# Column tiles of a short request: batches of twelve weight units in place of eight, twenty raw buffers in place of sixteen, three tiles for the last norm in place of four

## The chip, the cores and the metric

The kernel runs on one core of one Trainium2 chip. The time is what the device needs for one execution, in microseconds. Below, TensorE is PE (its weight loads are listed apart, as PEld), VectorE is DVE, ScalarE is ACT, GpSimd is POOL and SyncE is SP.

## What is computed

One layer of a bidirectional encoder is applied to two groups with the same weights: a prompt of 256 tokens and a sample of 1024 tokens, 1024 wide. Attention with several window dilations and gated MLP groups are mixed, a norm follows, then a mixture of 16 experts in which each expert chooses its tokens (32 of the prompt, 128 of the sample), and a last norm. What the change touches is the experts and the last norm:

```python
def expert(args):
    xe, wg, wu, wd = args                       # (cap, 1024), (1024, 2816), (1024, 2816), (2816, 1024)
    return (jax.nn.silu(xe @ wg) * (xe @ wu)) @ wd
ys = lax.map(expert, (xs, w_gate, w_up, w_down))
ys = ys * gates[..., None]
out = jnp.zeros_like(xt).at[idx.reshape(-1)].add(ys.reshape(-1, D))
...
x = layer_norm(DEEPNORM_ALPHA * x + ffn, ln2_g[l], ln2_b[l])
```

## The kernel before

The weights of an expert come as 66 units of 128 x 1024 float32 (512 KB each): 44 for gate and up (units 0 to 43, gate and up in turn), in five column chunks of 512 with eight units each and a sixth of 256 with four, and 22 for the down projection (units 44 to 65). SyncE loads each unit into one of 16 raw buffers (`RING`). ScalarE copies it into a high part (L913), VectorE subtracts this from the raw one to get the low part (`low`, L959); six slots (`SPLIT`) hold such pairs, and ScalarE may fill a slot again once TensorE has done the unit six before it. TensorE multiplies the 128 sample rows with each unit in six matmuls of 512 columns (`gate_up`, L640 to L642; `down`, L681); this is called a long matmul here.

The short request (32 prompt rows per expert) uses the raw units directly, in float32. As it has only 32 rows, four matmuls work side by side in four column tiles of the array (`short_gate_up`, L657; `short_down`, L694). This is done in batches: after the units in `BATCH_ENDS`, TensorE works off all units since the last batch, nine batches per expert. The end of a batch counts `s_raw` up by one. Only then may SyncE load over those raw buffers, so the batch's units stay in the ring until then. The ring is filled at the start of the experts; all later loads wait for the batch that frees their buffers.

The hidden values of a chunk are made like this: `silu` on ScalarE (L860) and `hidden` on VectorE (L1194) six and seven units after the chunk's end; for the short request `silu_short` (L867) and `hidden_short` (L1199) seven and eight units after it. TensorE then turns both in `hidden_transposes` (L669, L670) after the unit in `TURN_AT`, for which it waits for `s_mul` and `s_mul_p`. Six and seven units later ScalarE and VectorE split the turned tile (`hidden_high`, `hidden_low`). The gate and up banks rotate, and a chunk's first unit waits for the split of an earlier one. After unit 55 the sample rows of the next expert are turned (`xs_transposes`, L617, L622). The sum of an expert is scaled by ScalarE and added to rows in HBM by GpSimd's indirect transfers; GpSimd also gathers the rows of the expert after next.

The last norm of ten tiles of 128 tokens (all but what expert 15 adds) runs beside the last expert, on a ring of `FIN_RING` tiles called `fin`. For tile i, counted in units of expert 15: `final_stats` on VectorE at unit 20 + 4i (L1213, L1215), the rstd on GpSimd (L1344, L1345, L1353), `normalise` on ScalarE at unit 24 + 4i (L898), the gain on GpSimd (L1355), `final_bias` on VectorE at unit 28 + 4i (L1220), `store` from ScalarE's queue at unit 31 + 4i (L903). GpSimd fetches the first `FIN_RING` tiles up front; each further one inside its loop, after the gain of tile i and the store of tile i - 2:

```python
for i in range(TILES):
    ...
    nc.gpsimd.tensor_tensor(t, t, ln2_g, ALU.mult).then_inc(s_gain, 1)
    if 2 <= i < TILES - FIN_RING + 2:
        pool.wait_ge(s_out[(i - 2) % FIN_RING], 16 * ((i - 2) // FIN_RING + 1))
        fetch(i - 2 + FIN_RING)
```

All orders are written out by hand: each engine's program is one list, and what follows on an engine waits for what stands before it.

Of the kernel before, what the change touches and what calls it, by code (L numbers as in the profile page):

```python
# [8 lines left out]
F32R = mybir.dt.float32r  # L9
U32 = mybir.dt.uint32  # L10
# [5 lines left out]
P = 128  # L16
D = 1024
# [8 lines left out]
EXPERTS, FF = 16, 2816  # L26
FT = FF // P
# [10 lines left out]
CHUNK = 512  # L38
# [1 line left out]
NC = len(CHUNKS)  # L40
GU_UNITS = 44
UNITS = GU_UNITS + FT
RING = 16
SPLIT = 6
W_COLS = 256
UW = 1024
QUARTER = 256
FIN_RING = 4


def chunk_of(u):
# [5 lines left out]

BATCH_ENDS = [7, 15, 23, 31, 39, 43, 51, 59, 65]  # L60
NB = len(BATCH_ENDS)
FIRST_OF_BATCH = {end - (end - ([-1] + BATCH_ENDS)[i]) + 1: i for i, end in enumerate(BATCH_ENDS)}
CHUNK_END = [8 * c + 7 for c in range(NC - 1)] + [GU_UNITS - 1]

TURN_AT = [8 * c + 15 for c in range(NC - 2)] + [47, 51]
XS_TURN_AT = 55

FIN_AT = range(20, 60, 4)
# [19 lines left out]
def build(nc, a, outs):  # L88
# [10 lines left out]
    with ExitStack() as ctx:  # L99
# [63 lines left out]
        top_val, top_idx, top_idf = top[:, 0, :], top[:, 1, :].bitcast(U32), top[:, 2, :]  # L163
        aff = place("aff", 18944, 2, P)
        aff_e = place("aff_exp", 19872, 2, EXPERTS)
        gates = place("gates", 19904, 2, EXPERTS)
        idx = place("idx", 19952, 3, EXPERTS)[:, :, :].bitcast(U32)
        sm = place("softmax_small", 20032, 4)
        smx, ssum = sm[:, 0:2], sm[:, 2:4]

# [1 line left out]
        w_parts = place("w_parts", 20480, 2, SPLIT, UW, dt=F32R)  # L172
        xs_parts = place("xs_parts", 32768, 2, KT, CAP_S, dt=F32R)
        xs_short = place("xs_short", 50368, KT, P)
        h_parts = place("h_parts", 35328, 2, FT, CAP_S, dt=F32R)
        h_short = place("h_short", 40960, FT, CAP_P)
        sg = place("silu_gate", 41664, 2, CHUNK)
        hid = place("hidden", 42688, 2, CHUNK)
        sg_p = place("silu_gate_short", 43712, 2, P)
        hid_p = place("hidden_short", 43968, 2, P)  # L180
        xs = place("xs", 44736, D)
        xs_p = place("xs_prompt", 45760, D)
        ys = place("ys", 46784, D)
# [2 lines left out]
        ln2_g, ln2_b = ln2[:, 0, :], ln2[:, 1, :]  # L186
        rows_p = place("last_rows_short", 50112, QUARTER)

        fin = [place(f"fin{i}", at, D) for i, at in enumerate((16384, 17408, 18432, 51392))]
        fin_stats = place("fin_stats", 19840, 2, 6)  # L190
        idx_four = place("idx_four", 20064, 4)[:, :].bitcast(U32)
        out_idx = place("out_idx", 20048, 2)[:, :].bitcast(U32)
        nmr = place("minus_mean_rstd", 52832, TILES)
        id4 = place("quarter_rows", 17408, P)
        second = place("second_half", 17536, 2, CAP_S)
# [134 lines left out]
        @block.sync  # L330
        def _(sp):
            def load_win(n):
                if n >= 2:
                    sp.wait_ge(s_wl, n - 1)
                c = WUNITS[n][2]
                sp.dma_start(win_raw[:, n % 2], w_in[:, c:c + W_COLS].rearrange("(k p) f -> p k f", p=P)).then_inc(s_win[n % 2], 16)

            load_win(0)
            for t in range(TILES):
                sp.dma_start(x_rows[:, t], token_rows(a["x_prompt"], a["x_sample"], t)).then_inc(s_x[t], 16)  # L340
                if t == 5:
                    load_win(1)
            sp.dma_start(gln_g, a["gmlp_ln_g"][0:1, :].to_broadcast([P, AW])).then_inc(s_const, 16)
            sp.dma_start(gln_b, a["gmlp_ln_b"][0:1, :].to_broadcast([P, AW])).then_inc(s_const, 16)

            sp.wait_ge(s_job, x_jobs[7] + 1)
            sp.dma_start(rel_rows[0:N_BUCKETS + 1, :], a["rel_rows"]).then_inc(s_rel_in, 16)
            sp.dma_start(ws_rows, a["gmlp_w_s"][0].rearrange("g p q -> p g q")).then_inc(s_rows, 16)
            sp.dma_start(v_bias, a["b_in"][0:1, 2 * AW:3 * AW].to_broadcast([P, AW])).then_inc(s_const, 16)
            sp.dma_start(b_qk, a["b_in"][0, 0:2 * AW].rearrange("(e p) -> p e", p=P),  # L350
                         allow_slow_non_contiguous=True).then_inc(s_bs, 16)
            sp.dma_start(b_s, a["gmlp_b_s"][0].rearrange("g p -> p g"),
                         allow_slow_non_contiguous=True).then_inc(s_bs, 16)
            load_win(2)
            sp.wait_ge(s_free["dve"], freed[rel_jobs[-1]])
            sp.dma_start(rel_d[:, :], rel_bias[0:HEADS, :]).then_inc(s_rel_out, 16)
            for n in range(3, len(WUNITS)):
                load_win(n)

            sp.wait_ge(s_job, len(jobs))  # L360
            sp.wait_ge(s_rel_out, 16)

            def load_relT(h):
                if h >= 2:
                    sp.wait_ge(s_scored, 10 * (h - 1))
                src = bass.AP(tensor=rel_d.tensor, offset=h * REL, ap=[[1, P], [1, BIAS_W]])
                sp.dma_start(relT[:, h % 2, :], src).then_inc(s_relT[h % 2], 16)

            load_relT(0)
            load_relT(1)  # L370
            for i, name in enumerate(("ln1_g", "ln1_b")):
                sp.dma_start(ln1[:, i, :], a[name][0:1, :].to_broadcast([P, D])).then_inc(s_ln1, 16)
            sp.dma_start(wr, a["w_router"][0].rearrange("(k p) e -> p k e", p=P)).then_inc(s_ln1, 16)

            def load_x(t):
                if t >= 2:
                    sp.wait_ge(s_res, t - 1)
                sp.dma_start(x_again[:, t % 2], token_rows(a["x_prompt"], a["x_sample"], t)).then_inc(s_xa[t % 2], 16)

            for h in range(2, HEADS):  # L380
                load_relT(h)
            sp.wait_ge(s_sl, len(LOW_STEPS) * HEADS)
            sp.dma_start(wout[:, :, :], w_out.rearrange("(k p) f -> p k f", p=P)).then_inc(s_wout, 16)
            sp.wait_ge(s_qk, NU)
            load_x(0)
            load_x(1)
            for t in range(TILES):
                if t + 2 < TILES:
                    load_x(t + 2)
                sp.wait_ge(s_x1, t + 1)  # L390
                sp.dma_start(x1_d[t * P:(t + 1) * P, :], x1[:, t % 2]).then_inc(s_x1st[t % 2], 16)
                sp.wait_ge(s_ax1, t + 1)
                sp.dma_start(acc_d[t * P:(t + 1) * P, :], ax1[:, t % 2]).then_inc(s_x1st[t % 2], 16)

            for i in range(2):
                sp.wait_ge(s_x1st[i], 32 * (TILES // 2))
            for u in range(RING):
                if u == 12:
                    sp.wait_ge(s_x1T, TILES)
                if u == 14:  # L400
                    sp.wait_ge(s_log, TILES)
                sp.dma_start(unit_dst(u), unit_src(0, u)).then_inc(s_unit_in[u], 16)
            for i, name in enumerate(("ln2_g", "ln2_b")):
                sp.dma_start(ln2[:, i, :], a[name][0:1, :].to_broadcast([P, D])).then_inc(s_ln2, 16)


            for n in range(RING, EXPERTS * UNITS):
                e, u = divmod(n - RING, UNITS)
                if u in FIRST_OF_BATCH:

                    sp.wait_ge(s_raw, e * NB + FIRST_OF_BATCH[u] + 1)
                sp.dma_start(unit_dst(n), unit_src(n // UNITS, n % UNITS)).then_inc(s_unit_in[n % RING], 16)
# [3 lines left out]
        def _(pe):  # L416
# [227 lines left out]

            def short_gate_up(e, end):

                first = BATCH_ENDS[BATCH_ENDS.index(end) - 1] + 1 if end > 7 else 0
                for u in range(first, end + 1, 2):
                    c, ks, _ = chunk_of(u)
                    n, slot = CHUNKS[c][1], (e * UNITS + u) % RING  # L650
                    if ks[0] == 0 and c == 1 and e:
                        pe.wait_ge(s_ys, e)
                    elif ks[0] == 0 and c != 1 and e * NC + c >= 2:
                        pe.wait_ge(s_mul_p, e * NC + c - 1 if c else e * NC)
                    for i, k in enumerate(ks):
                        for g in range(4):
                            last = nc.tensor.matmul(psum[32 * g:32 * g + 32, short_bank(e, c), 0:n // 2].rearrange("p (j f) -> p j f", j=2),  # L657
                                                    xs_short[:, k, e % 4 * CAP_P:(e % 4 + 1) * CAP_P],
                                                    raw[:, slot:slot + 2, i * n + g * (n // 4):i * n + (g + 1) * (n // 4)],
                                                    start=k == 0, stop=k == KT - 1)  # L660
                last.then_inc(s_raw, 1)
# [58 lines left out]
        def _(act):  # L720
# [140 lines left out]

            def silu_short(e, c):
                n4 = CHUNKS[c][1] // 4
                act.wait_ge(s_raw, e * NB + BATCH_ENDS.index(CHUNK_END[c]) + 1)
                if e * NC + c >= 2:
                    act.wait_ge(s_mul_p, e * NC + c - 1)
                nc.scalar.activation(sg_p[:, c % 2, 0:n4], psum[:, short_bank(e, c), 0:n4], ACT.Silu).then_inc(s_silu_p, 1)  # L867
# [39 lines left out]
            for e in range(EXPERTS):  # L907
                for u in range(UNITS):
# [4 lines left out]
                    nc.scalar.copy(w_parts[:, HI, n % SPLIT, :], raw[:, n % RING, :]).then_inc(s_hi, 1)  # L913
                    if u - 6 in CHUNK_END:
                        silu(e, CHUNK_END.index(u - 6))
                    if u - 7 in CHUNK_END:
                        silu_short(e, CHUNK_END.index(u - 7))
                    if u - 6 in TURN_AT:
                        hidden_high(e, TURN_AT.index(u - 6))
                    if u == 5 and e:  # L920
# [13 lines left out]
        def _(dve):  # L934
# [287 lines left out]
            for e in range(EXPERTS):  # L1222
                if e == 0:
                    xs_low(0)
                for u in range(UNITS):
# [2 lines left out]
                    low(w_parts[:, LO, n % SPLIT, :], raw[:, n % RING, :], w_parts[:, HI, n % SPLIT, :]).then_inc(s_lo, 1)  # L1228
                    if u - 7 in CHUNK_END:
                        hidden(e, CHUNK_END.index(u - 7))  # L1230
                    if u - 8 in CHUNK_END:
                        hidden_short(e, CHUNK_END.index(u - 8))
                    if u - 7 in TURN_AT:
                        hidden_low(e, TURN_AT.index(u - 7))
                    if u == XS_TURN_AT + 8 and e < EXPERTS - 1:
# [154 lines left out]
```

## Time and profile before

| | us |
|---|---|
| median of three runs | 2869.34 |
| lowest, highest | 2867.61, 2870.3 |
| the profiled execution | 2870.11 |
| its span in the profile | 2868.1 |

| engine | busy us | share of the span |
|---|---|---|
| TensorE, matmuls | 2750.5 | 96% |
| TensorE, weight loads | 2206.9 | 77% |
| VectorE | 1822.9 | 64% |
| ScalarE | 1571.4 | 55% |
| GpSimd | 186.0 | 6% |

The experts run from about 815 us to 2850 us; an expert in the middle takes 126 us. The ends of matmuls are modelled and overlap the next start, so distances are best read from start to start. Matmuls in float32 of the short request have two records each, so a batch of eight gate and up units has 64. A duration of VectorE is a little longer than the distance to its next start. In the list of waits the engine and line that waited stand first, then what ended the wait.

### The profile page before, as it was taken

To read this page: it belongs to the slowest core of one execution; us is meant where nothing else is said; L and a number is where in the kernel's file an instruction comes from. 1 tells how busy PE (TensorE), PEld (TensorE's weight loads), DVE (VectorE), ACT (ScalarE), POOL (GpSimd) and SP (SyncE) were. 2 spreads that over 40 slices of the span, in tenths; PEclk is the share of its full clock that TensorE was granted. 3 is DMA by queue.
4 is the path that set the end of the run, shared out by engine and by line. 5 is a ranking of instruction groups with operands and counts; after the bars stand their busy time and mean duration, and the time that the engine had idled before them with its cause. 6 is when DMAs were issued, how large, how long until landed. Compare 5 with 4: busy or idle time off the path is not lost.

```text
span 2868.1 us, 50679 instructions
## 1 busy us (share of the span) xinstructions
PE 2750.5 (96%) x21293; PEld 2206.9 (77%) x21293; DVE 1822.9 (64%) x2258; ACT 1571.4 (55%) x1998; POOL 186.0 (6%) x155
## 2 busy tenths in 40 slices
PE   8999999999469999999999999999999999999996
PEld 8998798978357777777777777777777777777774
DVE  4431356554666666676676767667676767676688
ACT  3202477732156666666666666666666666666653
POOL 0100000000000000000000000000000000000054
PEclk9999999999789999999999999999999999999998
DMA  5000110112447878888787878778787877878795
GB/s 178 30 30 15 44 43 29 73 72 100 181 140 264 296 286 278 295 298 283 277 295 274 287 283 312 269 281 291 276 294 272 312 270 278 293 276 293 282 335 197
DMA packets 293024, 636.93 MB, mean 222 GB/s; under 512 B 22356, under 2 KB 68308, under 8 KB 292756
## 3 DMA queue, kind: packets, MB, share of 16 engines
q1 hardware_dynamic: 282140, 601.05, 57.8%
q0 software_dynamic: 9024, 26.87, 3.4%
q10 hardware_dynamic: 1632, 5.77, 0.5%
q8 instruction: 168, 2.75, 0.4%
q14 instruction: 60, 0.48, 0.0%
HBM read 607.34 MB, written 26.28 MB: 221 GB/s over the span
## 4 chain that ended last, share of the span: by engine, by line
PE 90%; DVE 5%; issue 1%; DMA 1%; ACT 1%; POOL 1%; SPq 0%; ACTq 0%; DVEq 0%; POOLq 0%
PE banks L681 16%; PE banks L436 12%; PE banks L640 12%; PE banks L641 11%; PE banks L642 11%; PE banks L657 11%; PE banks L694 5%; PE banks L538 4%; PE banks L527 2%; PE banks L669 1%; PE banks L518 1%; PE banks L519 1%; DVE w_parts L959 1%; PE banks L485 1%; DMA fin<-acc_rows 1%
## 5 line engine op out<-in xcount | busy, mean ns | idle before, releaser
L959 DVE TENSOR_TENSOR w_parts<-raw_units,w_parts 128x1024 fp32r<-128x1024 f32 x1056 | 1282.2, 1233 | 594.5 <-ACT w_parts L913 556.6
L913 ACT CAST w_parts<-raw_units 128x1024 fp32r<-128x1024 f32 x1056 | 1106.5, 1052 | 736.2 <-PE banks L642 370.6
L640 PE MATMUL banks<-w_parts,xs_parts 128*128 128x512 f32 (+1 forms) x1536 | 583.4, 380 | 8.3 <-DVE w_parts L959 8.3
L642 PE MATMUL banks<-w_parts,xs_parts 128*128 128x512 f32 (+1 forms) x1536 | 573.0, 373 | 0.0
L641 PE MATMUL banks<-w_parts,xs_parts 128*128 128x512 f32 (+1 forms) x1536 | 573.0, 373 | 0.0
L681 PE MATMUL banks<-w_parts,h_parts 128*128 128x512 f32 x2112 | 506.3, 396 | 5.9 <-DVE h_parts L959 4.0
L681 PEld LDWEIGHTS banks<-w_parts,h_parts 128*128 128x128 f32 x2112 | 392.6, 189 | 103.1 <-issue 17.0
L640 PEld LDWEIGHTS banks<-w_parts,xs_parts 128*128 128x128 f32 x1536 | 290.2, 189 | 97.1 <-issue 42.6
L642 PEld LDWEIGHTS banks<-w_parts,xs_parts 128*128 128x128 f32 x1536 | 290.2, 189 | 51.3
L641 PEld LDWEIGHTS banks<-w_parts,xs_parts 128*128 128x128 f32 x1536 | 290.5, 189 | 47.9
L657 PE MATMUL banks<-raw_units,xs_short 128*32 128x256 f32 (+1 forms) x6144 | 324.1, 363 | 0.0
L657 PEld LDWEIGHTS banks<-raw_units,xs_short 128*32 128x32 f32 x6144 | 185.0, 110 | 114.8 <-issue 16.4
L436 PE MATMUL banks<-win_parts,x_parts 128*128 128x256 f32 x1440 | 175.2, 284 | 0.0
L436 PEld LDWEIGHTS banks<-win_parts,x_parts 128*128 128x128 f32 x1440 | 173.4, 192 | 0.0
L694 PE MATMUL banks<-raw_units,h_short 128*32 128x256 f32 x2816 | 161.9, 381 | 0.0
L1324 POOL DMA_INDIRECT acc_rows<-ys,idx x15 | 31.1, 2073 | 1725.9 <-ACT ys_prompt L894 1725.9
L1051 DVE CUSTOM_DVE_ANT_0 scored<-banks,relT 128x1024 f32<-128x1024 f32 (+1 forms) x80 | 85.1, 1064 | 88.8 <-PE banks L519 88.5
L694 PEld LDWEIGHTS banks<-raw_units,h_short 128*32 128x32 f32 x2816 | 86.4, 110 | 66.8 <-issue 14.4
L538 PE MATMUL banks<-v_rows,probsT 128*128 128x64 f32 x1088 | 130.6, 272 | 0.0
L538 PEld LDWEIGHTS banks<-v_rows,probsT 128*128 128x128 f32 x1088 | 128.1, 192 | 0.1
L436 PE MATMUL banks<-x_parts,win_parts 128*128 128x512 f32 (+1 forms) x576 | 110.4, 354 | 0.0
L436 PE MATMUL banks<-wout_hi,catT_parts 128*128 128x512 f32 x320 | 105.9, 402 | 4.0 <-DVE wout_lo L959 3.9
(177 smaller groups left out, 2107.7 us busy)
## 6 DMA issues: line engine op xcount, KB each, us to landing
raw_units<-in_w_gate SPq DMA_DIRECT2D x352, 512.0 KB, 7.1
raw_units<-in_w_up SPq DMA_DIRECT2D x352, 512.0 KB, 7.9
raw_units<-in_w_down SPq DMA_DIRECT2D x352, 512.0 KB, 7.7
win_raw<-in_w_in SPq DMA_DIRECT2D x10, 1024.0 KB, 5.4
relT<-rel_bias SPq DMA_DIRECT2D x8, 960.0 KB, 4.6
x_rows<-x SPq DMA_DIRECT2D x10, 512.0 KB, 2.6
acc_rows<-ax SPq DMA_DIRECT2D x10, 512.0 KB, 2.6
fin<-acc_rows POOLq DMA_DIRECT2D x10, 512.0 KB, 8.0
```

The costliest lines, as they stand in the source:

```text
L436: last = nc.tensor.matmul(out, w_of(wp), x_of(xp), start=first and n == 0, stop=last_one and n == 2)
L527: last = nc.tensor.transpose(psum[:, 4 + kt // 4, kt % 4 * P:(kt % 4 + 1) * P], probs[:, m % 3, kt * P:(kt + 1) * P], ident)
L538: last = nc.tensor.matmul(psum[:, 6 + m % 2, 0:HD], probsT[:, m % 2, kt, :], v_rows[:, gtile[g] + kt, h * HD:(h + 1) * HD], start=kt == 0, ...
L640: nc.tensor.matmul(out, xs_parts[:, HI, k, :], w_hi, start=k == 0, stop=False)
L641: nc.tensor.matmul(out, xs_parts[:, LO, k, :], w_hi, start=False, stop=False)
L642: last = nc.tensor.matmul(out, xs_parts[:, HI, k, :], w_lo, start=False, stop=k == KT - 1)
L657: last = nc.tensor.matmul(psum[32 * g:32 * g + 32, short_bank(e, c), 0:n // 2].rearrange("p (j f) -> p j f", j=2), xs_short[:, k, e % 4 * ...
L681: last = nc.tensor.matmul(psum[:, pair(e, NC)[half], :], h_parts[:, h_part, f, :], w_parts[:, w_part, slot, half * 512:half * 512 + 512], ...
L694: last = nc.tensor.matmul(psum[32 * g:32 * g + 32, short_bank(e, NC), 0:QUARTER], h_short[:, f, :], raw[:, (e * UNITS + GU_UNITS + f) % RI ...
L913: nc.scalar.copy(w_parts[:, HI, n % SPLIT, :], raw[:, n % RING, :]).then_inc(s_hi, 1)
L959: return nc.vector.tensor_tensor(out, whole, high.bitcast(F32), ALU.subtract)
L1051: link(nc.vector.tensor_tensor_reduce(out=scored[:, n % 2, 0:L], in0=src, in1=bias, scale=1.0, scalar=-3e38, op0=ALU.add, op1=ALU.max, acc ...
```

## The change

The batches become larger: they end after units 11, 23, 35, 43, 55 and 65. The raw ring has 20 buffers; the first units from 16 on wait for `s_idx`, since they lie over tiles of the routing. The silu and hidden of a chunk's short part move to seven and eight units after the batch that ends or holds the chunk (`SHORT_BATCH`). The transposes of the chunks stand after units 19, 27, 31, 39, 47 and 51. The last norm gets three tiles instead of four, at other places; a few small tiles move.

```diff
-RING = 16
+RING = 20
 SPLIT = 6
...
-FIN_RING = 4
+FIN_RING = 3
...
-BATCH_ENDS = [7, 15, 23, 31, 39, 43, 51, 59, 65]
+BATCH_ENDS = [11, 23, 35, 43, 55, 65]
...
+SHORT_BATCH = [min(i for i, b in enumerate(BATCH_ENDS) if b >= end) for end in CHUNK_END]
+
-TURN_AT = [8 * c + 15 for c in range(NC - 2)] + [47, 51]
+TURN_AT = [19, 27, 31, 39, 47, 51]
...
-        gates = place("gates", 19904, 2, EXPERTS)
-        idx = place("idx", 19952, 3, EXPERTS)[:, :, :].bitcast(U32)
+        gates = place("gates", 52864, 2, EXPERTS)
+        idx = place("idx", 52896, 3, EXPERTS)[:, :, :].bitcast(U32)
...
-        fin = [place(f"fin{i}", at, D) for i, at in enumerate((16384, 17408, 18432, 51392))]
+        fin = [place(f"fin{i}", at, D) for i, at in enumerate((43712, 46784, 51392))]
...
+                if u == 16:
+
+                    sp.wait_ge(s_idx, 1)
                 sp.dma_start(unit_dst(u), unit_src(0, u)).then_inc(s_unit_in[u], 16)
...
-                first = BATCH_ENDS[BATCH_ENDS.index(end) - 1] + 1 if end > 7 else 0
+                first = BATCH_ENDS[BATCH_ENDS.index(end) - 1] + 1 if end != BATCH_ENDS[0] else 0
...
-                act.wait_ge(s_raw, e * NB + BATCH_ENDS.index(CHUNK_END[c]) + 1)
+                act.wait_ge(s_raw, e * NB + SHORT_BATCH[c] + 1)
...
-                    if u - 7 in CHUNK_END:
-                        silu_short(e, CHUNK_END.index(u - 7))
+                    for c in range(NC):
+                        if u == BATCH_ENDS[SHORT_BATCH[c]] + 7:
+                            silu_short(e, c)
...
-                    if u - 8 in CHUNK_END:
-                        hidden_short(e, CHUNK_END.index(u - 8))
+                    for c in range(NC):
+                        if u == BATCH_ENDS[SHORT_BATCH[c]] + 8:
+                            hidden_short(e, c)
```

## Rows read from the trace of the kernel before

**Rows 1.** The page, part 4: shares of the chain that ended last, by engine.
```profile
PE 90%; DVE 5%; issue 1%; DMA 1%; ACT 1%; POOL 1%; SPq 0%; ACTq 0%; DVEq 0%; POOLq 0%
```

**Rows 2.** Waits from 1000 to 2700 us: total, times, longest.
```profile
DVE w_parts L959 <- ACT w_parts L913: 490.5, 221, 4.5
...
PEld banks L681 <- DVE w_parts L959: 2.8, 14, 0.2
```

**Rows 3.** Timeline of PE around a batch of eight units: start, duration, what.
```profile
1458.89 0.39 PE L642 MATMUL banks<-w_parts,xs_parts 128*128 128x512 f32 x1
1459.20 3.66 PE L657 MATMUL banks<-raw_units,xs_short 128*32 128x256 f32 x64
1462.80 0.50 PE L640 MATMUL banks<-w_parts,xs_parts 128*128 128x512 f32 x1
...
1463.60 0.40 PE L640 MATMUL banks<-w_parts,xs_parts 128*128 128x512 f32 x1
```

**Rows 4.** Timeline of PE around a batch of six down units.
```profile
1445.33 2.80 PE L694 MATMUL banks<-raw_units,h_short 128*32 128x256 f32 x48
1448.06 0.50 PE L640 MATMUL banks<-w_parts,xs_parts 128*128 128x512 f32 x1
```

**Rows 5.** Timeline of all engines after the batch at unit 31.
```profile
1508.55 0.50 PE L640 MATMUL banks<-w_parts,xs_parts 128*128 128x512 f32 x1
...
1511.66 1.05 ACT L913 CAST w_parts<-raw_units 128x1024 fp32r<-128x1024 f32 x1
...
1512.52 0.68 DVE L1194 TENSOR_TENSOR hidden<-silu_gate,banks 128x512 f32<-128x512 f32 x1
...
1513.12 0.68 DVE L959 TENSOR_TENSOR h_parts<-banks,h_parts 128x512 fp32r<-128x512 f32 x1
...
1513.72 1.22 DVE L959 TENSOR_TENSOR w_parts<-raw_units,w_parts 128x1024 fp32r<-128x1024 f32 x1
...
1514.85 0.28 DVE L1199 TENSOR_TENSOR hidden_short<-silu_gate_short,banks 128x128 f32<-128x128 f32 x1
...
1519.57 0.60 PE L669 MATMUL banks<-ident,hidden 128*128 128x128 f32 x4
```

**Rows 6.** DMA from 1500 to 1560 us: GB/s in 40 equal slices.
```profile
GB/s 391 389 389 345 22 0 46 323 372 349 361 398 421 399 139 0 79 306 412 423 410 426 410 412 399 415 412 101 5 0 11 0 156 366 412 421 423 401 393 224
```

**Rows 7.** The chain that ended last, in the last expert: start, duration, what.
```profile
2769.59 1.21 DVE fin_stats L1213 x2
2771.13 1.09 POOL veps L1344
...
2773.79 1.80 POOL minus_mean_rstd L1353
2775.61 1.25 ACT fin L898
...
2779.29 9.58 DMA fin<-acc_rows
2788.89 1.30 DVE fin_stats L1213 x2
```

**Rows 8.** Timeline of DVE: the statistics of tile 9.
```profile
2825.89 1.27 DVE L1213 BATCH_NORM_STATS2 fin_stats<-fin 128x6 f32<-128x512 f32 x2
```

**Rows 9.** DMA issues around 2768, 2779 and 2817 us: last number, us to landing.
```profile
fin<-acc_rows POOLq DMA_DIRECT2D x1, 512.0 KB, 3.5
...
fin<-acc_rows POOLq DMA_DIRECT2D x1, 512.0 KB, 9.6
...
fin<-acc_rows POOLq DMA_DIRECT2D x1, 512.0 KB, 4.3
```

**Rows 10.** PE at the first gather; then line 1312 (short gathers, four), its landings.
```profile
806.66 1.94 PE L617 MATMUL banks<-ident,xs 128*128 128x128 f32 x8 [7.00 <-DMA xs<-x_rows,idx]
...
DMA to landing us min/median/max: 5.2/8.0/8.3
```

**Rows 11.** Timeline of POOL behind the last expert.
```profile
2850.86 0.22 POOL L1344 TENSOR_SCALAR veps<-mv 128x1 f32<-128x1 f32 x1 [15.24 <-DVEq L1249]
```

More of the change, by code:

```diff
@@ L174, in build @@
         xs_short = place("xs_short", 50368, KT, P)
[L175 to L180, printed above, removed]
+        h_parts = place("h_parts", 34816, 2, FT, CAP_S, dt=F32R)
+        h_short = place("h_short", 40448, FT, CAP_P)
+        sg = place("silu_gate", 41152, 2, CHUNK)
+        hid = place("hidden", 42176, 2, CHUNK)
+        sg_p = place("silu_gate_short", 43200, 2, P)
+        hid_p = place("hidden_short", 43456, 2, P)
         xs = place("xs", 44736, D)
@@ L187, in build @@
         rows_p = place("last_rows_short", 50112, QUARTER)
-        fin = [place(f"fin{i}", at, D) for i, at in enumerate((16384, 17408, 18432, 51392))]
-        fin_stats = place("fin_stats", 19840, 2, 6)
-        idx_four = place("idx_four", 20064, 4)[:, :].bitcast(U32)
-        out_idx = place("out_idx", 20048, 2)[:, :].bitcast(U32)
+        fin = [place(f"fin{i}", at, D) for i, at in enumerate((43712, 46784, 51392))]
+        fin_stats = place("fin_stats", 52848, 2, 6)
+        idx_four = place("idx_four", 52948, 4)[:, :].bitcast(U32)
+        out_idx = place("out_idx", 52944, 2)[:, :].bitcast(U32)
         nmr = place("minus_mean_rstd", 52832, TILES)
```

## The prediction

> **What bounds the kernel now.** I read four views in this order. First the chain of work that ended last: TensorE carries 90% of it and VectorE 5% [rows 1], so time is won or lost where TensorE stands or works longer. Then the waits between 1000 and 2700 us, thirteen whole experts: VectorE idles 490.5 us for ScalarE, while the weight loads of TensorE wait for VectorE's low parts 14 times, 0.2 us each [rows 2], and no row of that view has the matmuls themselves waiting. Then the timelines of single experts, for what a batch of the short request costs and how much later the helpers come. Last the chain over the last expert, where VectorE, GpSimd and the output tiles rule instead of TensorE [rows 7].
>
> **Fewer batches (three per expert go).** A batch starts at 1459.20, 0.31 us after the last long matmul; the next long matmul starts at 1462.80, and the fourth after it (the first, third and fourth pitches together) at 1463.60 [rows 3]. A batch of 64 records thus lasts 3.60 us from start to start; one of 48 records 2.73 us [rows 4]. The difference over 16 records is 0.054 us each, so 64 records are worth 3.44 us. From 1458.89 to 1463.60 is 4.71 us; off go 3.44 us of records and four long pitches of 0.227 us (0.91 us), and 0.36 us stays: the price of going into the column tiles and back. The records stay the same in number; nine batches become six, so 3 x 0.36 = 1.08 us is removed per expert, on the path. The page "TensorEngine Tiling (Array Packing)" of the Trainium skill, section Key Properties, says that a change of tiling mode drains the engine; by that rule alone the change would end 16 us faster, as rival 5 works out from the rows; all that speaks against it lies outside that rule.
>
> **Transposes that now follow a batch too closely.** TensorE turns the hidden tiles of column chunks 1, 3 and 4 after units 27, 39 and 47, and each waits for the hidden_short of the same chunk, which VectorE now makes after units 31, 43 and 51. Each lies four units after a batch (23, 35, 43) and not eight or more, since hidden_short is made eight units after the batch's end. Counted from T, the first long matmul after a batch (1508.55), eight units take until the transposes at 1519.57, 11.02 us, so four units (less 4 x 1.36) end at T + 5.58 [rows 5]. Who comes later? VectorE after the same batch: hidden at 1512.52, hidden low at 1513.12, low part at 1513.72, hidden_short from 1514.85 to 1515.13, T + 6.58 [rows 5].
> - Chunk 1: the same sequence without the hidden low (0.60 us), since that moves to unit 34: T + 5.98.
> - Chunk 3: neither hidden nor hidden low. The low part then waits for ScalarE's copy, which ends at 1512.71 [rows 5]; 1.13 us on, hidden_short starts and ends at T + 5.60.
> - Chunk 4: the hidden of the 256-column chunk comes before it; I take 0.33 us for it, half of the 0.60: T + 5.71.
> To each I add 0.25 us for the signal and for the weight load that TensorE could otherwise do beforehand (the start-to-start 0.31 us into a batch is the nearest row). The transposes start at T + 6.23, 5.85 and 5.96, later than T + 5.58 by 0.65, 0.27 and 0.38 us, 1.30 us per expert. Behind the waiting transposes stand all further long matmuls. Bounds: 0.6 us (signal and load for nothing) to 2.0 us. Per expert therefore +0.22 us, with bounds -0.5 and +0.9; over 15 experts +3 us (-7 to +14). Moved further: hidden_low of chunk 1 goes to unit 34, and unit 32 waits for it; by the same addition it ends at about T + 11.4, and TensorE asks at T + 12.2. That is hidden with 0.8 us to spare, and if the spare is gone, each 0.1 us costs 1.5 us in all.
>
> **Twenty raw buffers.** With batches of twelve, eight units lie loaded ahead at a batch's end, as with sixteen and eight. Loading runs at about 410 GB/s [rows 6], so a unit of 0.52 MB takes 1.28 us against 1.36 us of TensorE; twelve take 15.4 us of the roughly 22 us between two batches. SyncE issues them behind the same wait. No cost; if the queue fell behind, TensorE would first eat the six split units.
>
> **Three tiles for the last norm.** This is the large term. In iteration i GpSimd does the rstd, waits for ScalarE's normalisation, multiplies by the gain and only then fetches again: with four tiles tile i+2, with three tile i+1. So far two tiles are under way: statistics of tile 3 at 2769.59, rstd chain, normalisation at 2775.61, fetch of tile 5 at 2779.29, landing 9.58 us later, statistics of tile 5 at 2788.89 [rows 7]. That is 9.70 us plus a landing, for two tiles. With three tiles the same chain is run for every tile. The statistics of tile 9 start at 2825.89 [rows 8]: 56.4 us for six tiles, 9.4 us each. With three, each takes 9.7 us plus its landing; the six landings that the loop shows are 3.5, 9.6, 3.6, 8.9, 7.4 and 4.3 us [rows 9] (first, second and last stand there), short where the weight queue is quiet, long where it loads. I place the bursts: after the batch at 35 twelve units load, and the fetch of tile 5 falls into it (9 us); the bursts after 43 (eight units) and 55 (two) are missed or touched; five landings of about 3.8 us. Sum 6 x 9.7 + 9 + 5 x 3.8 = 86 us, instead of 56.4: +30 us. TensorE, which needs 1.36 us a unit and thus 5.4 us for the four units of a tile, stands in the rest; its six split units are used up after the first stop. Tile 3 too is fetched only after the gain of tile 2 and no longer up front: +1 us, since that gain ends before the statistics of tile 3 do now. Taken back: behind tile 9 there is one batch of ten units instead of eight and six, 4 x 0.43 + 0.36 = -2 us, and that goes again for TensorE's slower clock after standing; I count -1. Last expert: +30. Bounds: all landings at 3.5 us and a shorter chain (rival 2) +15; all landings busy, 9 us, 6 x 18.7 - 56.4 = +56.
>
> **Start.** Units 16 to 19 and the two gain rows now load when the indices are ready, at the moment of the first gathers. TensorE waits for the first gather until 806.66; the gather of the short request lands in 5.2 us when alone and 8.0 to 8.3 us among weight loads [rows 10]. +3 us (0 to 5), as nothing else covers it: the transposes, the split and the first unit follow in series.
>
> **Sum.** 3 + 30 + 3 = +36 us on the profiled execution, 2870.1 us (span 2868.1 us and 2.0 us around it), 2906 us; the median of the three runs is 0.8 us below that execution, so 2905 us.
>
> **The rivals.**
> 1. Everything as above, 2893 to 2920 us: chance 0.50.
> 2. GpSimd's chain gets shorter once VectorE stands. One step of it took 1.09 us beside a working VectorE [rows 7] and 0.22 us beside a resting one [rows 11]. With 8.3 us in place of 9.7 and landings of 3.5 us, 6 x 11.8 - 56.4 = +14 us, so 2889 us, range 2880 to 2893. Against it: most of the chain lies right behind the statistics, where VectorE works on four low parts. Chance 0.22. The Trainium skill, "SBUF — State Buffer", section Who interferes with whom, says that a VectorE instruction with two inputs in SBUF and a GpSimd instruction that reads SBUF exclude each other for the whole instruction; this is the rule behind this rival, and it would hold as soon as VectorE waits for a fetch.
> 3. Every fetch meets a weight burst: 9 us each, +56 us, 2931 us. For it: half of the landings so far. Against it: when TensorE stands, the ring is soon full and the queue quiet. Chance 0.12.
> 4. Loads that fall behind at the start of an expert (scatter and gather run there) reach TensorE, since twelve long units in a row drain what eight did not. The 0.2 us waits [rows 2] show how near the end is. At 1.5 us each in 15 experts, +23 us, 2928 us. Chance 0.08.
> 5. The other side, faster: the batch price saved in full, with no waiting at the transposes and the tile chain hidden: 15 x 1.08 = 16 us, 2853 us. It takes hold if a tile's chain stays near 9.4 us a tile (say a gain at unit 24 + 4i overlapping the statistics of the next), and decides from under 2 us per tile more. Against it: the code gives GpSimd no fetch before the gain, and 9.7 + 3.5 = 13.2 us is the least that rows show. Chance 0.05.
> That the change does not do what it says, six batches and not nine, is excluded by the list of ends. 0.03 stay for no change within 0.2%, bounds of several terms at once.
>
> **How the numbers follow.** 2905 us is the likeliest case. The range takes nearly all of rival 2 and reaches up to between rivals 4 and 3: 2882 to 2930 us; it leaves out about 0.09 above and 0.09 below. Slower by over 0.2% (5.7 us, about what can be told from no change): cases 1 to 4, 0.92. Within: 0.03. Faster: 0.05.
>
> **What the profile will show.** The six batches per expert with 96 records each and 80 in the last, and an expert of the middle within 1 us of 126 us; TensorE waiting 0.3 to 0.7 us at the transposes of chunks 1, 3 and 4 for hidden_short; in the last expert statistics 12 to 19 us apart, VectorE waiting for fin from acc_rows at each, and TensorE waiting for low parts of the weights, some 30 us. I am wrong if the middle experts move by more than 1 us each, or if the statistics stay under 11 us apart.

## The result

| | us |
|---|---|
| before, median of four runs | 2869.66 |
| after, median of four runs (2906.73 to 2911.42) | 2907.27 |
| ratio | 1.0135 (1.0118 to 1.0153) |
| predicted | 2905 (2882 to 2930) |

The changed kernel is 37.6 us slower; the spans, 2905.2 and 2868.1 us, differ by 37.1 us. The lines of the profile after answer to those shown of before; line numbers are higher by five to seven. The chain of the page, part 4, answers to [rows 1]:

```profile
PE 84%; DVE 7%; issue 3%; ACT 2%; DMA 2%; POOL 2%; ACTq 0%; SPq 0%; POOLq 0%; DVEq 0%
```

TensorE has lost 6 points of the chain, though its busy time is nearly the same (2745.7 us, it was 2750.5). Where does the time sit? ScalarE scales the short rows of every expert but the last once, 15 times in all, and these starts serve as milestones. Before, they were at 946.00, 1071.98 and 2712.29 us (first, second and last); after:

```profile
948.88 0.47 ACT L899 ACTIVATE ys_prompt<-banks,gates 128x256 f32<-128x256 f32 x1
1074.93 0.47 ACT L899 ACTIVATE ys_prompt<-banks,gates 128x256 f32<-128x256 f32 x1
...
2716.53 0.47 ACT L899 ACTIVATE ys_prompt<-banks,gates 128x256 f32<-128x256 f32 x1
```

Up to the first milestone 2.9 us are lost. From first to last it was 1766.29 us and is 1767.65 us: 1.4 us over 14 experts, 0.10 us each. From the last one to the end of the span it was 155.8 us and is 188.7 us: 32.9 us. So nearly all of it is the last expert. The waits of TensorE, in total, times and longest:

```profile
PE banks L674 <- DVE hidden_short L1205: 33.0, 18, 11.3
PE banks L645 <- DVE w_parts L965: 12.5, 2, 8.0
...
PE banks L622 <- DMA xs<-x_rows,idx: 10.2, 1, 10.2
```

The first row holds two things: fifteen waits of 0.4 us, one in each expert but the last, at chunk 1 (thirteen of them, 5.1 us, between 1000 and 2700 us), and 27.0 us in three waits of the last expert, in which VectorE is late with everything. The second row has 4.5 us from the start of the experts, which were there before, and 8.0 us of the last expert. The last row is the first gather, 10.2 us in place of 7.00 us [rows 10].

With 5.0 us of two smaller rows (L686) TensorE waits 40.0 us in the last expert. In the kernel before it was 9.7 us:

```profile
PE banks L681 <- DVE h_parts L959: 4.0, 1, 4.0
PE banks L640 <- DVE w_parts L959: 3.8, 3, 2.4
PE banks L681 <- DVE w_parts L959: 1.9, 1, 1.9
```

So 30.3 of the 32.9 us are waiting.

The chain in the last expert answers to [rows 7], start, duration, what:

```profile
2779.33 1.30 DVE fin_stats L1219 x2
2780.65 0.22 DVE mv L1221
2780.95 1.09 POOL veps L1351
2782.11 1.41 POOL rstd L1352
2783.61 0.74 POOL minus_mean_rstd L1360
2784.38 1.25 ACT fin L903
...
2788.12 3.56 DMA fin<-acc_rows
2791.71 1.30 DVE fin_stats L1219 x2
...
2801.14 7.27 DMA fin<-acc_rows
2808.43 1.30 DVE fin_stats L1219 x2
```

The statistics of one tile (2779.33), the rstd steps, the normalisation (2784.38), the gain, then the fetch (2788.12), and the statistics of the very next tile (2791.71) as soon as it has landed. Before, one such turn served two tiles. VectorE's timeline for tiles 3, 4, 5 and 9 shows what its idle time ended with; [rows 8] is the last of them before:

```profile
2779.33 1.29 DVE L1219 BATCH_NORM_STATS2 fin_stats<-fin 128x6 f32<-128x512 f32 x2 [9.66 <-DMA fin<-acc_rows]
2791.71 1.29 DVE L1219 BATCH_NORM_STATS2 fin_stats<-fin 128x6 f32<-128x512 f32 x2 [2.44 <-DMA fin<-acc_rows]
2808.43 1.29 DVE L1219 BATCH_NORM_STATS2 fin_stats<-fin 128x6 f32<-128x512 f32 x2 [6.17 <-DMA fin<-acc_rows]
...
2863.99 1.29 DVE L1219 BATCH_NORM_STATS2 fin_stats<-fin 128x6 f32<-128x512 f32 x2 [2.70 <-DMA fin<-acc_rows]
```

From tile 3 to tile 9 it is 84.7 us, where it was 56.4 us. All seven tiles wait for their fetch, 36.1 us in all.

### The profile page after: what moved, and what is told of

Read it like the earlier page. It is cut to its first block, busy times and chain, and to the rows that moved or that the text cites. A ratio compares the mean times of both kernels' runs of the same rounds, so it can differ in the third digit from the quotient of the medians.

```text
span 2905.2 us, 50679 instructions
## 1 busy us (share of the span) xinstructions
PE 2745.7 (95%) x21293; PEld 2208.4 (76%) x21293; DVE 1821.7 (63%) x2258; ACT 1568.5 (54%) x1998; POOL 196.6 (7%) x155
## 4 chain that ended last, share of the span: by engine, by line
PE 84%; DVE 7%; issue 3%; ACT 2%; DMA 2%; POOL 2%; ACTq 0%; SPq 0%; POOLq 0%; DVEq 0%
PE banks L686 14%; PE banks L441 12%; PE banks L645 10%; PE banks L662 10%; PE banks L646 10%; PE banks L647 10%; PE banks L699 5%; PE banks L543 4%; PE banks L532 2%; PE banks L674 2%; DVE w_parts L965 2%; DMA fin<-acc_rows 1%; ACT w_parts L918 1%; PE banks L523 1%; PE banks L524 1%
## 5 line engine op out<-in xcount | busy, mean ns | idle before, releaser
L686 PE MATMUL banks<-w_parts,h_parts 128*128 128x512 f32 x2112 | 500.6, 394 | 5.1 <-DVE w_parts L965 3.4
L686 PEld LDWEIGHTS banks<-w_parts,h_parts 128*128 128x128 f32 x2112 | 392.7, 188 | 96.4 <-issue 11.4
L662 PE MATMUL banks<-raw_units,xs_short 128*32 128x256 f32 (+1 forms) x6144 | 317.5, 362 | 0.0
```

What stands on the lines that cost most here:

```text
L686: last = nc.tensor.matmul(psum[:, pair(e, NC)[half], :], h_parts[:, h_part, f, :], w_parts[:, w_part, slot, half * 512:half * 512 + 512], ...
```

## The experiments

The theory: three tiles for the last norm cost the 31 us or so of the last expert; in the middle experts a gain of about 1 us from three fewer batches is eaten by three waits at the transposes; the loads beside the first gathers cost the 3 us at the start. The main rival: the longer batches, with their bursts of twelve loads, are to blame, and a batch has no price of its own.

### Four tiles again: after_four

```diff
-FIN_RING = 3
+FIN_RING = 4
-fin = ... enumerate((43712, 46784, 51392))]
+fin = ... enumerate((43712, 46784, 51392, 45760))]
...
             dve.wait_ge(s_raw, EXPERTS * NB)
+            dve.wait_ge(s_out[3], 32)
```

> The changed kernel with four tiles for the last norm again (the fourth over xs_prompt, which is free there until the end); all else as changed. My theory: the ring of three costs about 31 us in the last expert, since every tile then waits for the gain of the tile before it plus a landing. Then this comes to 2872 to 2876 us: before, plus 2.9 us at the start, plus 15 x 0.1 us. The rival: the long batches and their bursts of twelve loads hold up the last expert, whatever the ring; then it stays above 2895 us.

Measured: 2876.6 us, ratio to before 1.0023 (1.0013 to 1.0033), span 2872.8 us. That is 32.4 us of the changed kernel's 2905.2 us of span given back by one tile. The median lies just above the stated 2872 to 2876 us, far from the rival's 2895 us; between the medians of the changed kernel and of this one lie 30.7 us. The statistics of tiles 3 and 9 now stand at

```profile
2771.28 1.28 DVE L1219 BATCH_NORM_STATS2 fin_stats<-fin 128x6 f32<-128x512 f32 x2
...
2831.19 1.27 DVE L1219 BATCH_NORM_STATS2 fin_stats<-fin 128x6 f32<-128x512 f32 x2
```

59.9 us apart, near the 56.4 us of before. What stays against before stands mostly outside the last norm: later experts (2.1 us at the first milestone, 948.05 us) and 0.1 us per expert. From the last milestone to the end it is 156.9 us, still 1.1 us more than before.

### Three tiles in the kernel before: before_three

```diff
-FIN_RING = 4
+FIN_RING = 3
-fin = ... enumerate((16384, 17408, 18432, 51392))]
+fin = ... enumerate((16384, 17408, 18432))]
```

> The kernel before with three tiles for the last norm and nothing else. My theory: the chain per tile of 9 to 10 us plus a landing of 3.6 to 7.4 us replaces 9.4 us per tile here too, so 2898 to 2906 us, statistics 12 to 17 us apart. The rival (batches and bursts are to blame): under 2880 us.

Measured: 2904.2 us, ratio 1.0120 (1.0103 to 1.0137), 35 us more than before, with batches of eight and sixteen raw buffers. The statistics of tiles 3, 4 and 9:

```profile
2771.38 1.29 DVE L1213 BATCH_NORM_STATS2 fin_stats<-fin 128x6 f32<-128x512 f32 x2 [3.29 <-DMA fin<-acc_rows]
2786.81 1.29 DVE L1213 BATCH_NORM_STATS2 fin_stats<-fin 128x6 f32<-128x512 f32 x2 [8.28 <-DMA fin<-acc_rows]
...
2860.30 1.29 DVE L1213 BATCH_NORM_STATS2 fin_stats<-fin 128x6 f32<-128x512 f32 x2 [5.59 <-DMA fin<-acc_rows]
```

88.9 us from tile 3 to 9, the single distances 13.1 to 18.3 us. From the last milestone to the end it is 190.8 us, 35.0 us more than before and even 2.1 us more than in the changed kernel. One part of the change alone makes its loss in the last expert, and taking that part out of the change takes nearly all of it away. This settles the large term; it needs no larger batches.

### Two more batches: before_eleven

```diff
-BATCH_ENDS = [7, 15, 23, 31, 39, 43, 51, 59, 65]
+BATCH_ENDS = [7, 15, 23, 31, 39, 43, 47, 51, 55, 59, 65]
```

> The kernel before with two more batches per expert (ends after units 47 and 55 as well). No transposes come nearer to their hidden_short by that. If going into the column tiles and back costs 0.36 us, an expert grows by 0.72 us (125.97 to 126.69 us) and the whole by about 11 us, to 2880 to 2882 us. The rival: a middle expert of the changed kernel did not get shorter because a batch has no price of its own; then it stays at 2870 us.

Measured: 2877.4 us, ratio 1.0028 (1.0018 to 1.0037), 8 us more. A batch has a price. The first two milestones give an expert of 126.64 us where it was 125.97 to 125.98 us:

```profile
945.55 0.47 ACT L894 ACTIVATE ys_prompt<-banks,gates 128x256 f32<-128x256 f32 x1
...
1072.19 0.47 ACT L894 ACTIVATE ys_prompt<-banks,gates 128x256 f32<-128x256 f32 x1
```

0.66 us for two batches, 0.33 us each, less than the 0.36 us expected. From the first to the last milestone the profiled execution is 9.2 us longer than before, but its first milestone comes 0.5 us earlier, and from the last one to the end it takes 154.0 us in place of 155.8 us, though it has the two batches as well. TensorE waits 8.3 us there in place of 9.7 us. So the last expert pays nothing for its own two batches, and for these reasons the total came out below the expected 2880 us. Why it is even shorter, no run shows.

### Hidden values of the short request earlier: four_early

On top of the four tiles, silu_short and hidden_short are done behind unit six after the batch's end. They need nothing but the batch, and both engines stand at that point until the first long unit after the batch is done.

```diff
-                        if u == BATCH_ENDS[SHORT_BATCH[c]] + 7:
+                        if u == BATCH_ENDS[SHORT_BATCH[c]] + 6:
                             silu_short(e, c)
...
-                        if u == BATCH_ENDS[SHORT_BATCH[c]] + 8:
+                        if u == BATCH_ENDS[SHORT_BATCH[c]] + 6:
                             hidden_short(e, c)
```

> The changed kernel with four tiles, and silu_short and hidden_short each directly behind ScalarE's and VectorE's work on unit six after the batch's end, instead of seven and eight after it; so hidden_short is done before VectorE takes up its next low parts. My theory: the gain of three batches (1.08 us per expert) is there and eaten by three waits of TensorE at the transposes; without them a middle expert takes 124.9 to 125.0 us in place of 126.07 us, and the whole 2855 to 2859 us. The rival: the gain of larger batches is not there at all (then 126 us and 2873 us).

Measured: 2860.3 us, ratio 0.9969 (0.9958 to 0.9981), a kernel 0.3% faster than before. TensorE's waits between 1000 and 2700 us are empty. VectorE now does both values right after the batch, ahead of the next low part:

```profile
1491.25 0.49 DVE L1205 TENSOR_TENSOR hidden_short<-silu_gate_short,banks 128x128 f32<-128x128 f32 x2 [3.29 <-ACT silu_gate_short L872]
1493.63 1.23 DVE L965 TENSOR_TENSOR w_parts<-raw_units,w_parts 128x1024 fp32r<-128x1024 f32 x1 [1.90 <-ACT w_parts L918]
```

The first milestones are at 948.26 and 1073.27 us, 125.01 us apart. In after_four, which waits at the transposes, most experts take 126.06 to 126.12 us, in the changed kernel 126.05 to 126.10 us, typically 126.07 us. So the three waits cost 126.07 - 125.01 = 1.06 us per expert, and the three batches are worth 125.98 - 125.01 = 0.97 us, 0.32 us each, as in the run before. The gain had been there all along and was eaten by the waits.

### Another order at the start: four_early_start

```diff
                 if u == 16:
+                    for i, name in enumerate(("ln2_g", "ln2_b")):
+                        sp.dma_start(ln2[:, i, :], ...).then_inc(s_ln2, 16)
                     sp.wait_ge(s_idx, 1)
+                    sp.wait_ge(s_gath, 16)
+                    sp.wait_ge(s_gath_p, 16)
...
-            for i, name in enumerate(("ln2_g", "ln2_b")):
-                sp.dma_start(ln2[:, i, :], ...).then_inc(s_ln2, 16)
```

> The kernel of the run before this (four tiles, hidden_short early) with another order at the start: the two gain rows load before the wait for the indices, as in the kernel before, and units 16 to 19 only when the first two gathers have landed. My theory: the 2 to 3 us that the experts start later come from these loads beside the gathers; the first scaled short rows (at 948 us) come back to 946 us or a little earlier, TensorE waits 7 us and not 10 us for the first gather, and the whole is 2 to 3 us shorter, 2856 to 2858 us. The rival: the later start comes from the longer first batch of twelve units, which stands before nothing that could hide it; then 948 us and 2860 us stay.

Measured: 2857.1 us, ratio 0.9958 (0.9946 to 0.9970), the fastest kernel here. TensorE's wait for the first gather, in four_early 10.3 us:

```profile
PE banks L623 <- DMA xs<-x_rows,idx: 7.2, 1, 7.2
```

The first milestone is at 943.86 us, 4.4 us earlier than in four_early, where I had expected 2 to 3 us. 3.9 us of it lie ahead of the first long matmul (814.23 us, there 818.15 us): 3.1 us in this wait, and 0.7 us ahead of the gathers, which the edit does not touch (TensorE's last wait before them ends at 798.23 us, there at 798.89 us). The other 0.5 us goes with the clock, as the last section tells. Between the two medians lie 3.2 us. The rival, that the longer first batch shows, falls: it is still there. The run moves the two gain rows and the four units at once, so it does not show which of them held up the gather.

### The fetch ahead of the gain: after_fetch_first

```diff
                 ...then_inc(s_frs, 1)
+                if 2 <= i < TILES - FIN_RING + 2:
+                    pool.wait_ge(s_out[(i - 2) % FIN_RING], ...)
+                    fetch(i - 2 + FIN_RING)
                 pool.wait_ge(s_norm, i + 1)
                 nc.gpsimd.tensor_tensor(t, t, ln2_g, ALU.mult).then_inc(s_gain, 1)
-                if 2 <= i < TILES - FIN_RING + 2:
-                    pool.wait_ge(s_out[(i - 2) % FIN_RING], ...)
-                    fetch(i - 2 + FIN_RING)
```

> The changed kernel (three tiles) in which GpSimd fetches tile i+1 right after the small rstd steps of tile i, ahead of the wait for the normalisation and the gain of tile i; the fetch still waits for the store of tile i-2, whose place it takes. My theory: the place in GpSimd's order is part of the period of 12 to 17 us; a store goes out 2.7 us after the start of the statistics and lands 2.6 to 7.3 us later, so the fetch goes out 6 to 9 us after the statistics and not 9 to 10; 1 to 3 us less per tile for seven tiles, 2888 to 2900 us. The rival: the three places alone set the period, since a tile is stored just before the fetch anyway; then 2904 to 2908 us.

Measured: 2896.5 us, ratio to before 1.0094 (1.0079 to 1.0109), 11 us less than the changed kernel. The order on GpSimd is thus part of the period, but the smaller one. The chain shows what takes its place:

```profile
2797.23 1.21 DVE fin_stats L1219 x2
...
2798.67 1.10 DVE fin L1226
...
2799.79 7.74 DMA y_sample<-fin
...
2807.82 7.07 DMA fin<-acc_rows
...
2814.91 1.30 DVE fin_stats L1219 x2
```

Statistics, the bias of the tile two before (2798.67), its store (7.74 us to land), then the fetch into the same place (7.07 us). With three places two landings in series can stand between the statistics of one tile and the next. They did so for tiles 6 and 7, where VectorE waited 10.41 and 8.71 us; tiles 5, 8 and 9 did not wait at all. With four places GpSimd waits for a store too, before two of six fetches in the kernel before (2.33 and 1.73 us) and four times in after_four (6.3 us in all). But there the fetch serves the tile after the next, and VectorE waited for fetches 1.0 us in all before and 2.2 us in after_four, where it was 36.1 us in the changed kernel.

## Why the prediction came out right

**The large term.** The step held: with three tiles the chain from statistics to gain runs for every tile. I had 86 us from tile 3 to tile 9; it took 84.7 us. The landings of tiles 4 to 9 were 3.56, 7.27, 3.75, 7.10, 3.64 and 3.80 us, 29.1 us together, and what remains is 55.6 us, 9.3 us a tile against my 9.7 us (8.7 to 8.8 us in three of the six turns, 9.4 to 10.2 us in the others). My landings were 9 us once and 3.8 us five times, 28 us; it was two long ones of 7 us, placed otherwise. The sum was right, the placing was not. Two smaller terms: tile 3 is 62.8 us behind the last milestone and was 57.2 us, so +5.6 us and not +1, since its fetch landed in 7.35 us; I had left its landing out. Behind tile 9 it is 41.2 us in place of 42.2 us, the -1 us forecast. Together 28.3 + 5.6 - 1.0 = 32.9 us, where I had 30. One thing the step left out: it names only the place of the fetch behind the gain, but after_fetch_first, with the fetch ahead of it, gives back 11 us only. The larger part of the loss comes with three places in whichever of the two orders.

**The transposes.** Hidden_short of chunk 1 ended where I had put it. After the batch, T is 1495.72 us:

```profile
1495.72 0.50 PE L645 MATMUL banks<-w_parts,xs_parts 128*128 128x512 f32 x1
...
1501.42 0.47 DVE L1205 TENSOR_TENSOR hidden_short<-silu_gate_short,banks 128x128 f32<-128x128 f32 x2
...
1501.85 0.63 PE L674 MATMUL banks<-ident,hidden 128*128 128x128 f32 x4 [0.40 <-DVE hidden_short L1205]
```

The second of the two values starts about 0.2 us after the first, so the first ends at about 1501.70, T + 5.98. TensorE starts at T + 6.13 and not at 6.23: signal and weight load take 0.15 us, not 0.25, and by the same reading 0.15 us at chunks 3 and 4 too. In chunks 3 and 4 (transposes at 1525.09 and 1541.01, T at 1519.33 and 1535.12) it is T + 5.76 and 5.89, against 5.85 and 5.96. The delays against T + 5.58 are 0.55, 0.18 and 0.31 us, 1.04 us together where I had 1.30. In four_early, where nothing waits there, the three transposes start at T + 5.58, 5.57 and 5.62, and the waits come to 1.06 us per expert by its milestones. Chunks 3 and 4 have no row among TensorE's waits; there only the weight loads of the transposes start late (0.42 and 0.50 us of idle time before them).

**The batches.** The term was too large by a tenth: 0.97 us for three, not 1.08. This was a slip in my sum: (3.60 - 2.73) / 16 x 64 is 3.48 us and not 3.44 us, so the rows themselves give 4.71 - 3.48 - 0.91 = 0.32 us a batch, which is what both runs measured. Both errors together explain the middle experts: -0.97 + 1.06 = +0.09 us by the experiments, +0.10 us measured, +0.22 us predicted. That the two nearly cancel was the forecast, and four_early shows that it was no sign of either missing.

**The ring of twenty.** No cost, as said. Between 800 and 2700 us ScalarE waited 97.4 us for weights before and 65.2 us after, and not one wait reached TensorE; rival 4 did not happen. This row was the largest of them before, 45.0 us:

```profile
ACT w_parts L918 <- DMA raw_units<-in_w_gate: 29.2, 55, 1.5
```

**The start.** +3 us said, 2.9 us measured, by the gather's wait of 10.2 us.

**The sum.** In the profiled executions it is 2.9 us at the start, 1.4 us in the middle and 32.9 us in the last expert, 37.1 us, where I had 3, 3 and 30, 36 us. That the total came so near is partly luck: the last expert was 2.9 us above its term and the middle experts 1.6 us below theirs, and within the last expert tile 3 was 4.6 us above and the six turns 1.5 us below.

**The rivals.** Rival 2 (a shorter chain) needed GpSimd's first step to fall from 1.09 towards 0.22 us; it stayed at 1.09 us, and VectorE was at work then, on the bias of an earlier tile and on low parts. Another step did get shorter, 0.74 us (2783.61) in place of 1.80 us [rows 7], in five of the six turns, so half of the rival was there. Its 8.3 us and its landings of 3.5 us throughout did not come. Rival 3 needed 9 us at every landing; they were 3.6 to 7.4 us. Rival 5 was wrong for this kernel, though half of it exists: without the two costs, four_early_start is 12.7 us faster than before, of the 16 us that it named.

One thing in the list of what would show me wrong was poor: I expected some 30 us of TensorE waiting for low parts of the weights. In the last expert it is 27.0 us at the transposes, for hidden_short, 11.4 us for low parts of the weights and 1.6 us for those of hidden values, 30.3 us more than before in all. The size was right, the name was not. VectorE is late all the same; the order of its work decides under which name the wait is listed. Of the waits of 0.3 to 0.7 us forecast at the transposes only the one at chunk 1 (0.55 us) is well inside; 0.18 us falls below.

## What to carry to other kernels

Where tiles go round a ring and the fetch stands behind the last use in one engine's order, count which tile each fetch serves: a ring smaller by one turned one chain for two tiles into one chain per tile, and cost 33 us in a last expert of 156 us, by work that had looked like a side job. Moving the fetch forward gave back a third of that, the fourth tile nearly all. When two sizes are changed at once to make room for each other, measure each alone, since a small gain can hide beside a large loss. And a consumer moved near to its producer should draw the producer's small steps forward with it, to the point where their engines stand idle anyway.

## What the runs showed of the hardware

- Going into four column tiles and back, between long matmuls, cost TensorE 0.32 to 0.33 us per batch, the same whether batches were taken away or added.
- A tile of 512 KB fetched on a second queue landed in 3.6 to 3.8 us or in 7.1 to 7.4 us, with nothing between, in the loop of the changed kernel. In other runs of the loop the spread was wider: 3.5 to 9.6 us in the kernel before, 3.5 to 7.8 us in before_three, with 4.4 and 4.6 us among them.
- TensorE's granted clock stood at 0.82 of 2.4 GHz on average between 2776 and 2870 us, where it stood still again and again; in the kernel before it was 1.00 in the thirteen middle experts and 0.93 in the last one between 2776 and 2850 us. No run shows what the slower clock cost there; the waits alone make 30.3 of the 32.9 us.

```profile
2776.00:2870.00 94.00, 60.92 (x492) 46.95 (x491) 63.98 (x66) 38.18 (x47) 42.94 (x33) 0.82 0.55 205
```

The columns are length, then busy time of PE, PEld, DVE, ACT and POOL, granted clock, DMA share and GB/s.
- After the wait for the first low part TensorE worked at a granted clock of 0.50 (1.2 GHz) for the first 3.6 to 4.8 us, 0.43 us from one long matmul to the next in place of 0.23 us. In four_early the last slow one started 4.8 us after the first (818.15 and 822.98 us), in four_early_start 3.6 us after it (814.23 and 817.78 us), with the same work behind. From the first long matmul to the first milestone it was 130.11 us there and 129.63 us here: 0.5 us that this stretch moves the experts from one execution to another.
